# Own-row projections of the second layer in plain fp32 on unsplit weights, in column tiles, with 16 weight slots

## The edit

- Query, output, up and down projections read the weights as they lie in the slot, in plain fp32. Panels go in pairs (two column halves, or gate and value). Two tiles of 64 output rows hold the 64 own tokens times either panel; four tiles of 32 output rows hold halo and sample, by panel and by parity of the quarter, and small matmuls with a matrix of ones and zeros add the parities while they turn the result.
- The split of these weights is gone; keys 1 and values are split with VectorE in place of GpSimd.
- From the output projection on there are 16 slots; the new ones lie in hh, parts, E, memB, the page chunks and xT. A slot is loaded again when its pair has been multiplied.
- The sample's memory cache is loaded after the key rows are turned, into E; page chunks are asked for by GpSimd in one sequence.
- Convolution, SiLU and product are one sequence for each of six blocks, without the split of the result. The shapes of three small outputs change.

```diff
+TURN = [(OUT1 + i) % SLOTS for i in range(4)] + list(range(SLOTS, SLOTS + 12))
...
 def on_vector(n):
-    g = PANEL_OF[n]
-    if g < L0:
-        return False
-    stage = L1_PANELS[g - L0][0]
-    return stage in "qoud"
+    return PANEL_OF[n] > L0
...
-            def own_quarter(n, b, kk, src, w, first, last_):
-                low_ready(pe, n)
-                for a, hs in ((0, src), (1, src[0:1])):
-                    for x in hs:
-                        last = mm(PS[0:OWN, b, 0:w], x[:, kk, 0:OWN], part(n, a, w),
-                                  start=(first and a == 0 and x is src[0]), stop=(last_ and a == 1))
-                done(n, last)
+            def own_mm(panels, bank, src, k0, h, first, last_):
+                for c, panel in enumerate(panels):
+                    rows = direct_rows(panel, h)
+                    last = mm(PS[64 * c:64 * c + 64, bank, 0:rows.shape[1]], src[:, k0 + h, :], rows, start=first, stop=last_)
+                return last
+            def extra_mm(panels, bank, src, k0, h, first, last_):
+                for par in range(2):
+                    for c, panel in enumerate(panels):
+                        rows = direct_rows(panel, h + par)
+                        o = 64 * par + 32 * c
+                        last = mm(PS[o:o + 32, bank, 0:rows.shape[1]], src[:, k0 + h + par, :], rows, start=first, stop=last_)
+                return last
+            def direct_pair(panels, banks, own, extra, k0, first, last_, midway=None):
+                arrived(panels)
+                for h in (0, 1):
+                    own_mm(panels, banks[0], own, k0, h, first and h == 0, False)
+                if midway:
+                    midway()
+                for h in (0, 2):
+                    extra_mm(panels, banks[1], extra, k0, h, first and h == 0, last_ and h == 2)
+                for h in (2, 3):
+                    last = own_mm(panels, banks[0], own, k0, h, False, last_ and h == 3)
+                last.then_inc(raw_used, 1)
...
+                for u in range(1, 6):
+                    BK[2 + u % 2].take(pe, ("up", u))
+                    BK[u % 2].take(pe, ("ue", u))
+                    for kh in range(2):
+                        direct_pair([("u", 2 * u + e, kh) for e in range(2)], (2 + u % 2, u % 2), ho, xe, 4 * kh, kh == 0, kh == 1,
+                                    (lambda: transposes(u - 1)) if kh == 0 else None)
...
+                if before is not None and direct(before):
+                    sp.wait_ge(raw_used, pair_of(before))
...
-                if g == L0 + L1_PANELS.index(("o", 1, 0)):
-                    sp.wait_ge(v1_ok, 4)
+                if g == OUT1 + 1:
+                    B4.get(sp, "krow")
                     mem_cache(1, cm_in)
```

More of the change, by code:

```diff
@@ L67, with direct, pair_of @@
 DEPTH = 4
[L70 to L73, removed]
+def direct(g):
+    return g >= L0 and L1_PANELS[g - L0][0] in "qoud"
+DIRECT = [g for g in range(NPANELS) if direct(g)]
+def pair_of(g):
+    return DIRECT.index(g) // 2 + 1
+PAIRS = {L1_PANELS[g - L0]: pair_of(g) for g in DIRECT}
+OUT1 = L0 + L1_PANELS.index(("o", 0, 1))
+HH_A, HH_B, PARTS_A, PARTS_B, VALUES, MEMORY, KEYS, PAGE_A, PAGE_B, PAGE_C, PAGE_D, XT = range(SLOTS, SLOTS + 12)
+TURN = [(OUT1 + i) % SLOTS for i in range(4)] + list(range(SLOTS, SLOTS + 12))
+SLOT_OF = [g % SLOTS if g < OUT1 else TURN[(g - OUT1) % len(TURN)] for g in range(NPANELS)]
 LAST_IN_SLOT = [max([p for p in range(g) if SLOT_OF[p] == SLOT_OF[g]], default=None) for g in range(NPANELS)]
@@ L79 @@
     FIRST_QUARTER.append(len(PANEL_OF))
-    _two = _g >= L0 and L1_PANELS[_g - L0][0] == "d" and L1_PANELS[_g - L0][2] == 5
-    PANEL_OF += [_g] * (2 if _two else 4)
+    if not direct(_g):
+        PANEL_OF += [_g] * 4
 QUARTERS = len(PANEL_OF)
-QU = FIRST_QUARTER[U0]
-PART_AT = [n % DEPTH if n < QU else (n - QU + DEPTH) % (2 * DEPTH) for n in range(QUARTERS)]
-PART_BEFORE = [max([m for m in range(n) if PART_AT[m] == PART_AT[n]], default=None) for n in range(QUARTERS)]
+PART_AT = [n % DEPTH for n in range(QUARTERS)]
+PART_BEFORE = [n - DEPTH if n >= DEPTH else None for n in range(QUARTERS)]
 def split_by(gi):
-    return min(2 * gi + DEPTH + 2 + (DEPTH if 2 * gi >= QU - 2 * DEPTH else 0), QUARTERS)
+    return min(2 * gi + DEPTH + 2, QUARTERS)
 def on_vector(n):
-    g = PANEL_OF[n]
-    if g < L0:
-        return False
-    stage = L1_PANELS[g - L0][0]
-    return stage in "qoud"
+    return PANEL_OF[n] > L0
 LOW_COUNT = []
@@ L186, in build @@
         sel = sb("sel", [P, SBH])
-        pickrow = sb("pickrow", [OWN, P])
+        pair = sb("pair", [P, 8])
         cv = sb("cv", [P, 232])
@@ L477, in build, with direct_rows, corners @@
         L1Q = {p: FIRST_QUARTER[L0 + i] for i, p in enumerate(L1_PANELS)}
-        PAGES_AT = {L1Q["v", 0, 0] + 1: (4,), L1Q["v", 0, 0] + 3: (5, 6), L1Q["v", 0, 0] + 5: (7,)}
+        def direct_rows(panel, h):
+            g = L0 + L1_PANELS.index(panel)
+            nk, w = panel_source(g).shape[1:]
+            return slots[SLOT_OF[g]][:, 0:nk * w].rearrange("p (k n) -> p k n", k=nk)[:, h, :]
+        def corners(ap):
+            return ap.rearrange("p (a n) -> p a n", n=OQ)[:, :, 0:HALO]
         block = ctx.enter_context(nc.Block())
@@ new lines, in extra_mm, with arrived @@
+            def extra_mm(panels, bank, src, k0, h, first, last_):
[5 more added lines that the diff above has]
+                return last
+            def arrived(panels):
+                for panel in panels:
+                    pe.wait_ge(*panel_in(L0 + L1_PANELS.index(panel)))
@@ L941, in key_piece, with row_transposes @@
+            def row_transposes(b, at, step, src, nf, half):
+                for f in range(nf):
+                    o = 64 * half
+                    last = tp(PS[:, b, step * f + at:step * f + at + OWNP], src[o:o + 64, P * f:P * f + P], ident[o:o + 64, o:o + 64])
+                return last
             def key_piece(i):
@@ L956, in keys_rest, with query_rows, query_norm @@
                     pe.wait_ge(kf, i - 1)
-                    fm_piece(key_piece(i), (2 * (i % 2), 2 * (i % 2) + 1), (hh, hl))
+                    fm_piece(key_piece(i), (2 * (i % 2), 2 * (i % 2) + 1), (hh, hl), midway=query_rows if i == 2 else query_norm)
             def queries_own():
[L960 to L969, removed]
+                B4.take(pe, "qo")
+                B5.take(pe, "qe")
+                pe.wait_ge(hq_ok, 1)
+                for kh in range(2):
+                    direct_pair([("q", c, kh) for c in range(2)], (4, 5), ho, xe, 4 * kh, kh == 0, kh == 1)
+            def query_rows():
+                B5.read(pe, "qe")
+                B7.put(pe, "qb1")
+                mm(PS[:, 7, :], pair[:, 2:3].to_broadcast((P, P)), qrow_e, start=True, stop=True).then_inc(B7.full, 1)
+                B4.read(pe, "qo")
+                for half, B, name in ((0, B4, "qT"), (1, B5, "mqT")):
+                    B.put(pe, name)
+                    row_transposes(B.b, HALO, OWN, qrow, 4, half)
+                    for j in range(4):
+                        last = mm(corners(PS[:, B.b, OWN * j:OWN * j + 2 * OQ]), qrow_e[:, P * j:P * j + P],
+                                  pair[:, 4 * half:4 * half + 4], start=True, stop=True)
+                    last.then_inc(B.full, 1)
+            def query_norm():
+                pe.wait_ge(msq_ok, 1)
+                B5.put(pe, "mss")
+                mm(PS[:, 5, 0:4 * OWN], ones[:, :], mtmp, start=True, stop=True).then_inc(B5.full, 1)
             def values_all():
@@ L1095, in ffn_input @@
-            def ffn_input(a):
-                BK[a].read(pe, ("o1", a))
-                tr_unit((B4, B5)[a], ("x2", a), [(OWN * k, x2[:, P * (4 * a + k):P * (4 * a + k) + P]) for k in range(4)])
+                B4.put(pe, "xo")
+                for k in range(KD):
+                    o = 64 * (k // 4)
+                    last = mm(PS[o:o + 64, 4, P * (k % 4):P * (k % 4) + P], xo[:, k, HALO:OQ], ident[:, :], start=True, stop=True)
+                last.then_inc(B4.full, 1)
+            def out_part(kh):
+                if not kh:
+                    B7.read(pe, "ph")
+                if kh:
+                    pe.wait_ge(mixl_ok, 1)
+                    BK[0].take(pe, "o1")
+                    BK[1].take(pe, "oe")
+                direct_pair([("o", c, kh) for c in range(2)], (0, 1), ho, xe, 4 * kh, kh == 1, kh == 0)
@@ new lines, in out_rows, with out_extras @@
+            def out_rows():
+                BK[0].read(pe, "o1")
+                tr_unit(B4, "x2", [(P * j, x2[:, P * j:P * j + P]) for j in range(4)])
+                pe.wait_ge(oss_ok, 1)
+                B7.put(pe, "oss")
+                for o in (0, 64):
+                    for q in (0, 64):
+                        last = mm(PS[o:o + 64, 7, 0:1], ident[:, q:q + 64], o_ss, start=(q == 0), stop=(q == 64))
+                last.then_inc(B7.full, 1)
+            def out_extras():
+                BK[1].read(pe, "oe")
```

(147 more changed lines are left out.)

382 lines of the change are left out of this document (148 added, 234 removed).

## The program it belongs to

```python
def layer_tail(x, tok, mq, mk, mv, q_norm, w_o, g_ffn, conv_prev, w_up, conv_w, conv_b, w_down):
    ...
    x = x + jnp.concatenate([tok, m_out], axis=-1) @ w_o
    y, conv_new = conv_ffn(rmsnorm(x, g_ffn), conv_prev, w_up, conv_w, conv_b, w_down)
    return x + y, conv_new

def conv_ffn(h, conv_prev, w_up, conv_w, conv_b, w_down):
    up = h @ w_up                                  # 1024 -> 2 * 2816
    gate, val = up[..., :D_FF], up[..., D_FF:]
    ...                                            # acc: 3-tap convolution of gate over tokens
    y = (jax.nn.silu(acc) * val) @ w_down          # 2816 -> 1024
```

## Baseline

| | before |
|---|---|
| median of 3 runs | 967.94 us |
| profiled execution | 966.03 us, span 964.3 us |
| PE busy | 894.3 us (93%) |
| VectorE, ScalarE busy | 435.2 us each (45%) |
| GpSimd busy | 346.6 us (36%) |
| HBM | 126.56 MB read, 135 GB/s over the span |
| chain that ended last | PE 76%, DVE 13%, ACT 5% |

### Profiler output for the unedited kernel

One profiled execution on the slowest core, in us unless ns is written; L12 is line 12 of the kernel. 1 busy time (PEld: TensorE's weight loads), 2 busy tenths in 40 slices (PEclk: granted clock), 3 DMA queues, 4 the chain that ended last, 5 costly groups with the idle time before them and its releaser, 6 DMA issues.

```text
span 964.3 us, 14998 instructions; the slowest of 8 cores (952.3 to 964.3 us)
## 1 busy us (share of the span) xinstructions
PE 894.3 (93%) x6197; PEld 772.7 (80%) x6197; DVE 435.2 (45%) x725; ACT 435.2 (45%) x813; POOL 346.6 (36%) x286
## 2 busy tenths in 40 slices
PE   3988999998999999999999999999998895989988
PEld 3767868887698899999999999999976673445554
DVE  4584042223822722211122311123667765479997
ACT  4744243444733544332343422345544413378866
POOL 3857234223044344444444444444525221000000
PEclk9999999978999899999999999999999997799999
DMA  8865411211012522222222223322366457899880
GB/s 265 242 179 164 140 43 48 84 56 43 1 45 88 173 90 89 88 88 88 88 88 88 89 88 97 105 71 78 110 228 198 148 192 241 273 315 325 294 310 12
DMA packets 85358, 131.54 MB, mean 136 GB/s; under 512 B 4467, under 2 KB 53757, under 8 KB 82966
## 3 DMA queue, kind: packets, MB, share of 16 engines
q1 hardware_dynamic: 82762, 113.74, 37.2%
q0 software_dynamic: 2528, 16.84, 5.1%
HBM read 126.56 MB, written 4.03 MB: 135 GB/s over the span
## 4 chain that ended last, share of the span: by engine, by line
PE 76%; DVE 13%; ACT 5%; POOL 2%; DMA 2%; issue 1%; SPq 0%; DVEq 0%; ACTq 0%
PE PS L536 52%; PE PS L573 7%; PE PS L931 4%; DVE E_r L1720 3%; DVE parts L1720 3%; PE PS L560 2%; PE PS L493 2%; POOL parts L2391 2%; DMA hh<-cache_mem_v 1%; DVE scr L1734 1%; PE PS L1070 1%; PE PS L741 1%; ACT parts L1192 1%; PE PS L857 1%; PE PS L738 1%
## 5 line engine op out<-in xcount | busy, mean ns | idle before, releaser
L2391 POOL TENSOR_TENSOR parts<-wring,parts 128x512 fp32r<-128x512 f32 (+1 forms) x232 | 312.9, 1355 | 408.1 <-ACT parts L1192 407.5
L536 PE MATMUL PS<-hh_r,parts 128*128 128x258 f32 x2048 | 378.2, 285 | 2.4 <-POOL parts L2391 1.2
L1192 ACT ACTIVATE parts<-wring 128x512 fp32r<-128x512 f32 (+2 forms) x292 | 177.2, 620 | 368.5 <-PE PS L536 300.9
L536 PEld LDWEIGHTS PS<-hh_r,parts 128*128 128x128 f32 x2048 | 320.8, 190 | 5.9 <-issue 2.7
L536 PE MATMUL PS<-hl_r,parts 128*128 128x258 f32 x1024 | 270.6, 284 | 0.0
L536 PEld LDWEIGHTS PS<-hl_r,parts 128*128 128x128 f32 x1024 | 195.0, 190 | 0.0
L536 PE MATMUL PS<-E_r,parts 128*128 128x258 f32 x1056 | 129.2, 283 | 0.0
L536 PEld LDWEIGHTS PS<-E_r,parts 128*128 128x128 f32 x1056 | 127.8, 189 | 0.1
L2028 DVE TENSOR_TENSOR xT<-xT,PS 128x516 f32<-128x516 f32 x32 | 22.1, 692 | 115.1 <-PE PS L536 115.1
L2072 DVE SCALAR_TENSOR_TENSOR scr<-scr,cv 128x512 f32<-128x512 f32 x22 | 16.7, 761 | 101.9 <-ACT scr L1479 101.9
L573 PE MATMUL PS<-parts,hh_r 128*128 128x512 f32 (+1 forms) x160 | 54.2, 412 | 5.1 <-POOL parts L2391 4.1
(11 more groups left out here) (356 smaller groups left out, 1144.3 us busy)
## 6 DMA issues: line engine op xcount, KB each, us to landing
wring<-w_ffn_up SPq DMA_DIRECT2D x30, 1024.0 KB, 5.2
wring<-w_ffn_down SPq DMA_DIRECT2D x12, 1024.0 KB, 5.7
wring<-w_mem_kv SPq DMA_DIRECT2D x8, 1024.0 KB, 11.0
wring<-w_in_gla SPq DMA_DIRECT2D x8, 1024.0 KB, 6.9
wring<-w_out SPq DMA_DIRECT2D x8, 1024.0 KB, 6.1
wring<-w_in_sb SPq DMA_DIRECT2D x8, 1024.0 KB, 5.6
E<-w_ffn_up SPq DMA_DIRECT2D x4, 1024.0 KB, 12.5
chunk<-w_ffn_up SPq DMA_DIRECT2D x4, 1024.0 KB, 13.0
```

The lines of the kernel that those rows point to most:

```text
L536: last = mm(PS[:, banks[c], 0:w], part(n, a, 512)[:, P * k:P * k + P], x[:, kk, o:o + w], start=(q == 0 and k == 0 and a == 0 and x is src ...
L1192: return fn(dst, src, ACT.Copy)
L2391: gp.tensor_tensor(part_as(n, 1, src, w), src, part_as(n, 0, src, w), ALU.subtract).then_inc(wlo_ok, 1)
```

## A guess before measuring

The prediction took own-row projection matmuls and the weight stream as bounds: stream start 791 - 12 us plus 134 us ends at 913 us, then some 7 us, a span near 920 us; forecast 922 us, range 900 to 944 us.

## On the chip

Slower: a run takes 1.1% more time than it did.

The changed kernel takes 983.14 us (median of 5 runs, 971.28 to 1041.32), the kernel before 967.94 us. The ratio is 1.0108, 95% interval 1.0069 to 1.0147: about 1% slower, where 922 us were forecast. Executions in which part of the chip ran at a lower clock raise a median, as here; they are left out of every ratio, and such cores out of the marks with an own place for the key panel. The profiled execution took 971.28 us, its span is 969.5 us.

The account below looks back on a forecast made before the run.

Parts of the forecast that it names:

- The sum that gave a span of 920 us: Whole kernel: weight transfers start near 779 us (791 - 12), take 134 us, end at 913 us, then some 7 us.
- The second sum: TensorE alone: output projection done near 825 us, plus 90 us of feed-forward and some gaps, giving the same span.
- The price of the old products: Own-row projections before the change: 24 matmuls of about 0.4 us, some 9.6 us for a pair of panels.
- The price of the new products: Own-row projections after the change: six sets of 0.86 us, 5.1 us a pair, if tiles of 64 columns overlap.
- The forecast that the transfers keep most of a gain of TensorE from showing: From 800 us on: DMA moves about 42 MB, 134 us at 315 GB/s, hiding most of TensorE's saving.
- The front: Work ahead of the weight stream: shrinks by perhaps 12 us, queries about 8 us, GpSimd's split a few more.
- The wait for the memory cache: Load of the sample's memory cache: loading it earlier takes away a 12.43 us wait and lets slots come free sooner.
- The strongest way to the other side: Paired projections: two 64-column tiles do not overlap, a pair costs 8.6 us, time stays near 970 us; slower given 0.03.

## Review

### Why the prediction was wrong

**Where the forecast sum and the trace part.** The sum that gave a span of 920 us was a weight stream that starts at 779 us and takes 134 us, and 7 us behind it. In the trace the stream starts at 806.75 us, ends near 940 us, so after some 134 us, and 29 us follow to the end of the span at 969.5 us. The length of the stream was right; 28 us were missed at its start and 22 us at its end. The second sum, TensorE's own, had the output projection done near 825 us and 90 us of feed-forward with some gaps; the first up product starts at 862.55 us, and from there to the last product it is 103.6 us. The outcome has two causes. The main one, why nearly nothing was gained: the new products cost TensorE as much as the old ones, 5.43 us in place of 5.6 us a pair of panels. The other, why the kernel became 1% slower: new waits put the last paged value product 15 us later (848.0 us in place of 833.0 us).

**The price of the old products was the step that failed.** The prediction took 0.4 us for each of the three products of a quarter, the mean duration that the groups list, and so 9.6 us for a pair of panels, about 165 us of TensorE in the feed-forward, and 19 us each in queries and output. But matmuls overlap: the last 84 products before the change run in 19.66 us, 0.234 us each, and the timeline shows starts 0.23 us apart under durations of 0.40 us. A pair of 24 products cost 5.6 us. The new form costs 5.43 us (3.58 us for own tokens and 1.85 us for halo and sample). The saving of TensorE's time was thus 0.2 us a pair, some 3 us in the whole feed-forward, and not 75 us, and under 1 us in queries and output, and not 18 us. The two numbers lay in the same view: 165 us of products cannot fit between the first up product at 854 us and the last at 961 us. Three fp32r products and the fp32 form in column tiles cost TensorE the same here.

The page "Perfetto Trace Analysis" of the Trainium skill, section "Tensor Engine Instruction (MATMUL, LD_WEIGHTS)", says that the reported end of a matmul is modelled from its size and not observed; the trace agrees in so far as each listed end, 0.40 us behind its start, lies past the next start, 0.23 us behind it. The page "TensorE: Matmul & The Clock Gate" of the Trainium skill, section "Back-to-back issue gap", gives 518 cycles at 2.4 GHz as the gap of an isolated matmul of 512 columns, an estimate of 0.216 us a product, and about 0.131 us for a sustained stream; the trace has 0.23 us between starts, near the first figure and far from the second.

**The price of the new products was nearly right, by luck.** Forecast were six sets of 0.86 us, 5.1 us a pair. Tiles of 64 columns do run side by side (starts 0.01 us apart), and the sets take 0.895 us for two tiles of 64 and 0.925 us for four of 32. But the 0.86 us came from reading the 16 records of the paged sum as 16 matmuls; they are 8, two sets, and ran mostly at the lower clock (0.74 granted in that stretch; 1061 ns is the median record of that group, 592 ns the shortest). The two errors cancel. The page "FP8 and Floating Point Precision" of the Trainium skill, section "TensorE Precision Notes", gives four passes for true fp32; four gaps of 0.216 us are an estimate of 0.86 us, and the measured 0.9 us a set agrees.

**What bounded the stage before was misread.** The prediction named the products and the weight stream. The split on VectorE stood in the chain nearly all the way from 864 us to 941 us, with VectorE busy 39.25 us of the 40 us from 880 us on. With one of three products left out of the up and down projections of the kernel before, TensorE had some 14 us less to do and the kernel took 0.998 of its time (0.992 to 1.004): TensorE did not set the pace. Nor did the stream: between 855 and 941 us its queue waited 62.5 us for VectorE's splits, and no split waited for a transfer. VectorE held the pace. The change took this work away and VectorE fell to 14.60 of 40 us, but TensorE was next, at almost the same pace. It is now busy 40.00 of 40 us. Two of the 17.5 pairs are half as wide and take 2.9 us each. With the 15.5 full ones of 5.43 us that is 89.9 us; the turns of the blocks and the small products between take 10.9 us, and the first own products, at the lower clock, 2.5 us more than later ones. That is 103.3 of the 103.6 us from the first up product to the last product. Leaving out most of the halo and sample products (25 us of TensorE) made the kernel 0.9867 of the time before, where the unaltered change stands at 1.0108. That shows TensorE as the bound there. The stage from the first up product to the end got 2.7 us shorter (106.3 to 103.6 us), with VectorE's work gone.

**The weight stream started late and did not set the end.** The panels for the new places wait for the last value product, and that ended at 806.7 us, not near 779 us. The stream, too, ended at about 940 us, as before the change. Sixteen slots let it run ahead, but only to a TensorE that takes until 966 us. The forecast that the transfers keep most of a gain of TensorE from showing was beside the point: there was hardly a gain for them to keep.

**The front grew, where the prediction had it shrink by 12 us.** Two losses show ahead of the first paged value product, and a run undid each; a third lies behind it:

- The second key panel lies in the slot of the first query panel. Before, a slot was free once its quarters were split; now it waits until the pair has been multiplied, and the chain of the slowest core shows 10.15 us for that transfer (5.1 us and more on the others), with TensorE standing still for 6.3 us (1.2 us and more). With a place of its own for that panel the scores start 3.7 us earlier, and the ratio to the kernel before is 1.0015 in place of 1.0108.
- VectorE reads the page chunks in another order: the second one now behind the last key piece and splits that VectorE took over, where it came ahead of that piece before. The gathers wait for those reads, and the first paged value product comes 71.5 us after the scores in place of 63.5 us. With the second chunk put back ahead of that piece, and the third moved ahead of the second softplus, it is 61.9 us, and the ratio is 1.0018.
- With both, the first paged value product starts at 808.3 us (811.4 us before the change, 823.0 us with it), and the profiled execution took 959.3 us; the other three runs took 972.82, 973.61 and 1030.55 us, and seven of the kernel before 962.05 to 973.07 us. That this kernel beats the one before is not shown.
- From the first to the last paged value product it is 25.0 us in place of 22.3 us, and 27.4 us with both edits. Weights asked for ahead of the last gathers have a part in it: with the stream held back until those gathers had landed it was 19.8 us, but TensorE then stood still for weights for 4.9 us in the feed-forward (median of the cores), and the ratio was 1.0118.

The ratios were each measured against the kernel before, the change's own and those of the two edits in different sessions, so the 0.9% of each is a difference of two ratios; the interval with the altered order (0.9959 to 1.0077) still overlaps that of the change (1.0069 to 1.0147). The split into 4 us and 9 us rests on the marks in one trace of each kernel, taken at the first paged value product.

**Clock.** From 720 to 760 us the granted clock was 1.00 on every core before and is 0.83 to 0.91 after; on the slowest cores it went from 0.96 to 0.84 between 840 and 880 us, but from 0.74 to 0.86 between 800 and 840 us. A value below 1.00 means that part of a stretch ran at 1.2 GHz in place of 2.4 GHz. On the slowest core TensorE stood still for 6.3 us behind the key panel, and the products after that started 0.21 us apart up to 740 us and 0.12 us apart from there. But with an own place for the key panel, where no such wait is left, the stretch still shows 0.87 to 0.92 on the cores whose marks were read, so that wait is not the only reason. In the second stretch four own-token products (8 records) from 852.90 us on, behind short waits of 1.0, 0.7 and 0.4 us, took 3.54 us, and the next four from 858.29 us on 1.89 us. No run took the clock apart from the waits, so its share of the 15 us stays open.

**What held.** The wait for the memory cache went away (its 12.43 us were the time from request to landing; TensorE had worked on for part of it and stood still for 8.8 us ahead of the paged values), VectorE and ScalarE were freed, the stream took its 134 us, and the tiles overlap as forecast. The strongest way to the other side was put as tiles of 64 columns that do not overlap, with a time near 970 us. The time came out there for another reason.

### What to carry to other kernels

Price a matmul by the spacing of starts, or by a run of them in the chain divided by its count, never by the listed mean duration. Check the sum against the stretch it must fit into. Read a transfer in the chain beside the idle time of the engine that needs it: the 14.56 us of the last gather cost TensorE 1.0 us of standing still. Ahead of a change that removes the work of one engine, ask which engine is next: here VectorE gave up 25 of 39 us in a 40 us stretch, and the stage got 3 us shorter. Here a slot that is released by the multiplication and not by the split came free later, and the panel that is needed next must not lie behind it; the same holds for gathers that wait for reads on an engine with a new order of work.

### What the runs showed that was not expected

- Leaving out the middle one of three fp32r products made the others slower: 0.30 us each in place of 0.234 us, in a stretch with a granted clock of 1.00 either way, so 0.10 us a quarter was won and not 0.23 us. Why is open.
- An fp32 matmul leaves two records in the trace, 0.43 us apart; counts of records are twice the counts of matmuls.
- Four 32-column tiles for the three rows of halo and sample cost 1.85 us of 5.43 us a pair, a third of TensorE's work in the stage.
- Weights asked for ahead of the last gathers made the stretch of paged value products 5.2 us longer (25.0 against 19.8 us), and the stream held back until after them cost 5.1 us at the end.
